# HGRN2 score products with a doubled first half of the scaled keys

### What does this kernel compute?

```python
def step(S, inp):                       # one chunk of 64 tokens
    qb, kb, vb, gb = inp
    b = jnp.cumsum(gb, axis=1)
    o_inter = jnp.einsum('bthk,bhkv->bthv', qb * jnp.exp(b), S)
    diff = jnp.where(causal, b[:, :, None] - b[:, None, :], -jnp.inf)
    att = jnp.einsum('bthk,bshk,btshk->btsh', qb, kb, jnp.exp(diff))
    o = o_inter + jnp.einsum('btsh,bshv->bthv', att, vb)
    k_dec = kb * jnp.exp(b[:, -1][:, None] - b)
    S = jnp.exp(b[:, -1])[..., None] * S + jnp.einsum('bshk,bshv->bhkv', k_dec, vb)
    return S, o
```

### Which lines change?

`ktil` gets 192 columns for each tile of 128 tokens. Columns 64 to 191 hold what the tile held before, and columns 0 to 63 hold a copy of columns 64 to 127. The first score product of a tile then loads columns 0 to 127 and writes all 128 partitions of its scores; the second loads columns 64 to 191, as many as before. VectorE makes the copy, one per half (128 partitions x 256 bf16), right behind the instruction that writes the keys, and waits for that one first. The transposes wait for the keys alone, the score products for the copy.

```diff
-            ktil = sa("ktil", [128, 1024], BF16)
+            ktil = sa("ktil", [128, 8, 192], BF16)
...
-                    ins = nc.tensor.transpose(out=pTr[:, t * 128:(t + 1) * 128], in_=ktil[:, lt * 128:(lt + 1) * 128], identity=identb[:, :])
+                    ins = nc.tensor.transpose(out=pTr[:, t * 128:(t + 1) * 128], in_=ktil[:, lt, 64:192], identity=identb[:, :])
...
-                pe.wait_ge(s_kk, QB[i, p, h, b])
+                pe.wait_ge(s_k2, QB[i, p, h, b])
...
-                    mm(pAtt[0:64, t * 128:t * 128 + 64], lhsT=ktil[:, c0:c0 + 64], rhs=qtil[:, c0:c0 + 64], start=True, stop=True)
-                    ins = mm(pAtt[:, t * 128 + 64:t * 128 + 128], lhsT=ktil[:, c0:c0 + 128], rhs=qtil[:, c0 + 64:c0 + 128], start=True, stop=True)
+                    mm(pAtt[:, t * 128:t * 128 + 64], lhsT=ktil[:, 4 * b + t, 0:128], rhs=qtil[:, c0:c0 + 64], start=True, stop=True)
+                    ins = mm(pAtt[:, t * 128 + 64:t * 128 + 128], lhsT=ktil[:, 4 * b + t, 64:192], rhs=qtil[:, c0 + 64:c0 + 128], start=True, stop=True)
...
-                stt(out=ktil[:, 512 * b:512 * b + 512], in0=X[2][:, :], scalar=-1.0, in1=X[3][:, :], op0=ALU.add, op1=ALU.mult).then_inc(s_kk, 1)
+                stt(out=ktil[:, 4 * b:4 * b + 4, 64:192], in0=tiles(X[2]), scalar=-1.0, in1=tiles(X[3]), op0=ALU.add, op1=ALU.mult).then_inc(s_kk, 1)
+                dve.wait_ge(s_kk, n)
+                cp(out=ktil[:, 4 * b:4 * b + 4, 0:64], in_=ktil[:, 4 * b:4 * b + 4, 64:128]).then_inc(s_k2, 1)
```

More of the change, by code:

```diff
@@ L475, in build @@
         FS = number((st,) + a for st, a in ORDER if st in ("qf", "q2"))
+        s_k2 = sem("key_twice")
         s_f, s_d1, s_scan, s_rec, s_mi, s_dc, s_m2, s_kk, s_qs, s_qt = sems(
@@ L1100, in qs, with tiles @@
                 nc.vector.tensor_tensor_scan(out=X[1][:, :], data0=X[2][:, :], data1=d1[:, :], initial=0.0, op0=ALU.mult, op1=ALU.max).then_inc(s_scan, 1)
+            def tiles(t):
+                return t[:, :].rearrange("p (c t) -> p c t", t=128)
             def halves(t):
```

### What did one profiled run look like?

How to read it: one execution, slowest core, us unless ns; L and a number is a source line. 1 busy time by engine, 2 the same in 40 slices (tenths; PEclk the granted TensorE clock), 3 DMA queues, 4 the chain that set the end, 5 groups by cost and what they waited for, 6 DMA issues and landing times.

```text
span 3648.9 us, 49869 instructions; the slowest of 8 cores (3599.7 to 3648.9 us)
## 1 busy us (share of the span) xinstructions
PE 2874.9 (79%) x14538; PEld 1307.7 (36%) x14538; DVE 2086.6 (57%) x3577; ACT 1488.6 (41%) x3340; POOL 665.8 (18%) x648
## 2 busy tenths in 40 slices
PE   4788779967888699736777786989677777779995
PEld 1344334423444244312333332444233333334442
DVE  4656456656655556546555545575556564455655
ACT  3545363234544362224444434522344444354213
POOL 1332110012322100112332311000122222110001
PEclk8899889988899899967888887999788888888786
DMA  4322335421423344252453342434134443424231
GB/s 92 63 50 44 71 49 76 67 41 25 74 38 59 61 65 71 39 132 63 114 125 90 101 97 50 79 69 76 28 84 119 111 107 96 88 42 78 56 59 47
DMA packets 84055, 264.17 MB, mean 72 GB/s; under 512 B 8784, under 2 KB 14928, under 8 KB 67408
## 3 DMA queue, kind: packets, MB, share of 16 engines
q0 software_dynamic: 26368, 159.43, 26.5%
q1 hardware_dynamic: 57424, 101.56, 9.3%
HBM read 371.80 MB, written 48.56 MB: 115 GB/s over the span
## 4 chain that ended last, share of the span: by engine, by line
PE 48%; DVE 18%; issue 12%; ACT 9%; DMA 6%; POOL 4%; SPq 1%; DVEq 1%; ACTq 0%; POOLq 0%
PE pR L780 11%; PE pR L705 11%; PE pR L603 6%; PE pR L769 6%; DVE hn L1085 4%; PE pR L575 4%; PE pR L731 3%; ACT SQ L842 2%; DVE C L1264 2%; DMA ss_out<-ssm 2%; PE pR L564 2%; DMA ssm<-st_in 2%; DMA hT<-xT 2%; PE pR L692 2%; ACT Sf L943 1%
## 5 line engine op out<-in xcount | busy, mean ns | idle before, releaser
L603 PE MATMUL pR<-w,hn 128*128 128x512 bf16 (+1 forms) x2176 | 544.7, 401 | 0.0
L705 PE MATMUL pR<-gT,w 128*128 128x512 bf16 x2048 | 525.8, 418 | 18.9 <-ACT gT L988 18.9
L780 PE MATMUL pR<-hn,w 128*128 128x512 bf16 x2048 | 492.1, 397 | 17.5 <-DVE C L1351 17.4
L731 PE MATMUL pR<-hn,w 128*128 128x512 bf16 x1024 | 292.5, 437 | 61.4 <-DVE hn L1085 61.4
L705 PEld LDWEIGHTS pR<-gT,w 128*128 128x128 bf16 x2048 | 210.3, 105 | 290.7 <-issue 124.6
L575 PE MATMUL pR<-hn,w 128*128 128x512 bf16 x1024 | 281.8, 427 | 39.2 <-DVE hn L1085 39.2
L603 PEld LDWEIGHTS pR<-w,hn 128*128 128x128 bf16 (+1 forms) x2176 | 213.7, 103 | 264.4 <-issue 75.4
L1249 DVE TENSOR_TENSOR hT<-hT,pR 128x512 f32<-128x512 f32 x256 | 172.9, 685 | 218.9 <-PE pR L705 218.7
L780 PEld LDWEIGHTS pR<-hn,w 128*128 128x128 bf16 x2048 | 202.4, 101 | 260.7 <-issue 98.7
L842 ACT ACTIVATE SQ<-hT 128x512 f32<-128x512 f32 (+1 forms) x288 | 168.2, 628 | 266.5 <-DVE hT L1249 141.5
L1433 POOL TENSOR_TENSOR SQ<-SQ 128x512 f32<-128x512 f32 (+1 forms) x108 | 140.9, 1305 | 741.3 <-ACT SQ L842 741.3
(11 more groups left out here) (180 smaller groups left out, 4519.1 us busy)
## 6 DMA issues: line engine op xcount, KB each, us to landing
w<-WAVZ POOLq DMA_DIRECT2D x32, 1024.0 KB, 10.4
w<-WO POOLq DMA_DIRECT2D x32, 1024.0 KB, 10.1
w<-WBUZ POOLq DMA_DIRECT2D x32, 1024.0 KB, 10.5
ssm<-st_in SPq DMA_DIRECT2D x128, 256.0 KB, 3.0
ss_out<-ssm SPq DMA_DIRECT2D x128, 256.0 KB, 3.1
w<-WAQF POOLq DMA_DIRECT2D x32, 512.0 KB, 6.2
w<-WG POOLq DMA_DIRECT2D x16, 1024.0 KB, 9.8
w<-WBV POOLq DMA_DIRECT2D x16, 1024.0 KB, 10.0
```

The costliest lines, as they stand in the source:

```text
L603: ins = mm(pp[0:M, :], lhsT=hn[:, kt, lt * 128:lt * 128 + M], rhs=w[:, kt, :], start=(kt == 0), stop=(kt == 7))
L705: ins = mm(pp[:, :], lhsT=w[:, a, (m % 4) * 128:(m % 4 + 1) * 128], rhs=gT[:, 8 * g + a, 512 * b:512 * b + 512], start=(a == 0), stop=(a = ...
L731: ins = mm(pp[:, :], lhsT=w[:, kt, (m % 4) * 128:(m % 4 + 1) * 128], rhs=hn[:, kt, c0:c0 + 512], start=(kt == 0), stop=(kt == 7))
L780: ins = mm(pp[:, :], lhsT=w[:, kt, off:off + 128], rhs=hn[:, kt, 512 * b:512 * b + 512], start=(kt == 0), stop=(kt == 7))
```

### How long did it take before?

| what | value |
|---|---|
| median time | 3618.93 us (3617.9 to 3623.2) |
| span of the profiled execution, slowest core | 3648.9 us |
| spans of the 8 cores | 3599.7 to 3648.9 us |
| PE (TensorE) busy | 2874.9 us, 79% |
| DVE (VectorE) busy | 2086.6 us, 57% |
| ACT (ScalarE) busy | 1488.6 us, 41% |
| POOL (GpSimd) busy | 665.8 us, 18% |
| chain that ended last | PE 48%, DVE 18%, issue 12%, ACT 9%, DMA 6%, POOL 4% |

### What was expected?

TensorE was taken to come nearest to setting the pace in the mixer stretches. From 3619 us, 25 us were taken off for shorter score products and 7 us added for the copy: 3601 us, range 3575 to 3622 us.

### Faster or slower?

The edit cost 1.2% of the run time.

The kernel got slower: 3662.24 us (3660.63 to 3668.17), beside 3621.06 us for the kernel before in the same rounds. The ratio is 1.0116, with a 95% interval of 1.0100 to 1.0132. That is 41 us more, outside the range of the prediction.

What follows compares the result with a forecast made beforehand.

Steps and rivals of the forecast that it cites:

- The burst: TensorE's score products: with equal loads eight take some 0.35 us in place of 1.13, 50 us of TensorE time.
- What the burst is worth: Mixer stretches: about half of TensorE's 50 us survives, 25 us; the rest turns into waits for state copies and masks.
- The price of the copy: VectorE, behind the keys: a short wait and the copy take 0.35 us together, 22 us in all.
- the way to the slower side: VectorE's copy waits for GpSimd's work on the same memory, delaying masks and state updates: about 3635 us; chance of slower 0.13.
- Where the copy stands: Mixer stretches: the copy hurts only where VectorE ends a wait, some third of the stretch, so 7 us.
- The clock: TensorE's clock, below full at 0.90 and 0.83: a denser TensorE may be granted less; no time given.

### Why was the prediction wrong?

The main cause: the 64 copies on VectorE, made right behind the keys, cost ten times what they were put at. In pass 0 each was stretched by GpSimd's work, nearly each lay on the chain of waits, and the wait that this gave TensorE also lowered its clock. With the copy alone, and score products as before, the kernel took 3692.47 us, 69 us more than the kernel before beside it (3623.27 us; ratio 1.0188). With the wide products and no copy (the scores within the first half of each tile left out) it took 3595.39 us (0.9918). With both, and the copies moved to places where VectorE waits, it took 3585.16 us (0.9903). With both as in the change it took 3662.24 us (1.0116). The two effects add up: 69 us for the copy less 28 us for the wide products make the 41 us that the change lost. The places, durations and clocks below are those of core 7.

- **The burst, right.** It was said that eight score products shrink from 1.13 to some 0.35 us once all loads are alike, 50 us in 64 bursts. They shrank to about 0.24 us, at a pitch of 0.03 us in place of 0.14. The Trainium skill, page "TensorE: Matmul & The Clock Gate", section "Weight-path perf modes", says that the fast weight load is used when 128 weights are loaded. These traces agree in so far as the pitch fell when the loads of 64 columns went.
- **What the burst is worth, about right in size but wrong in its place.** It was said that half of the 50 us survives, because TensorE comes nearest to setting the pace. In pass 0 it doesn't: the path of a head there runs over VectorE's reciprocals, key instructions and casts and ScalarE's copies, and with the wide products alone a head took 36.69 us, as before. The wide products alone gained 1.6 us up to the start of layer 3 of pass 0 and 27.8 us in the rest of the span. The 25 us that were forecast and the 28 us by the medians lie close together, but by luck: "half" was a judgement that named no pass, and nearly all of the gain is pass 1. TensorE's busy share, 79%, did not tell the two passes apart; the waits of one head would have.
- **The price of the copy, the step that failed.** It was put at 0.35 us with its wait, 22 us in all, of which 7 us count. Put in alone it cost 69 us, and on top of the wide products 67 us (3595.39 to 3662.24 us). The copies took 0.957 us in the mean, 61.2 us in all. The shortest took 0.20 to 0.23 us; in pass 0 they took 1.10 or 1.73 us, all 32 of them, because each began while GpSimd was working and ended some 0.08 us behind GpSimd's instruction. The Trainium skill, page "SBUF — State Buffer", section "Who interferes with whom", says that VectorE's copies can need a port pair that it shares with GpSimd, and that whoever comes second waits for the whole instruction. The traces agree for 50 of the 64 copies; 13 copies of pass 1 began inside a power of 128x5 numbers on GpSimd and took 0.23 us all the same. The prediction named this collision as the way to the slower side and priced it at 3635 us, which is still 27 us too low, and gave it 0.13. The kernel before already had the pattern in its trace: VectorE's product of 128x256 numbers, just ahead of the keys, took 1.80 us beside GpSimd's large product and 0.41 us elsewhere.
- **Where the copy stands, wrong.** It was said that the copy hurts in a third of the stretch. In pass 0 it hurt nearly every time: of the fourteen distances from one head to the next, twelve grew by 4.4 to 5.6 us. In the one followed it made 1.21 us between the first keys and the state update, and 1.84 us between the second keys and a cast of values. That cast is followed by ScalarE's copy of the transposed keys, for which TensorE waits. The wait for the copy itself, the one that the diff makes visible, cost nothing there: with the copy alone, for which nothing waited, a head still took 41.57 us.
- **The clock, seen with the wrong sign.** It was said that a denser TensorE may be granted less. With the wide products and no copy the mean granted clock was 0.887, beside 0.883 before. What happened with the copy is that TensorE stood idle for 4.10 us in the head followed (2.60 to 4.13 us in twelve heads), in place of 0.18 us (1.37 us at most), and then ran at 0.59 of full clock: eight products took 3.29 us in place of 1.89, and the way to the next state update grew by 1.95 us. Giving TensorE 16 useless products in that wait kept the clock at 1.00 and took the kernel from 3662.24 to 3648.18 us.

The head followed, from its first key instruction to the next head's, grew from 36.69 to 41.70 us: 3.05 us of copies, and 1.95 us in the step with the slow products, of which the useless products gave back 1.61. Up to the start of layer 3 of pass 0, after 16 heads, the core lost 73.2 us, 4.6 us a head; the rest of the span gave 20.8 us back; that leaves 52.4 us, and 41 us in the medians. The two numbers differ because a median is of the slowest core, and core 7 was the quickest one before.

Not fully settled: the later copies both avoid most of GpSimd's work and stand where VectorE waits. In pass 1 the place seems to have counted for more, by one execution of each: the 32 copies there took 21.6 us in place of 17.2, and yet the time behind the start of layer 3 of pass 0 was 8.7 us shorter than with the change. In pass 0 they took 9.0 us in place of 44.0 and also stood elsewhere; how much each gave alone was not tried.

### What carries over to other kernels?

An instruction of 0.2 us on an engine that is 57% busy can still take 1.1 to 1.7 us: look at what runs on GpSimd at the moment at which VectorE would start it, and put it where the trace shows VectorE waiting. Read what sets the pace stage by stage, over one turn of the loop, since the busy share of the whole run held two passes with different limits. And when a delay makes TensorE idle for microseconds, look at the granted clock behind the gap: the delay is paid there a second time.

### What was unexpected of the hardware?

- In the kernel after, on core 7, 50 of the 64 copies began during a GpSimd instruction and ended 0.07 to 0.09 us behind its end; 13 others also began during one, a power of 128x5 numbers, and took 0.23 us. With the copies moved, the shortest took 0.20 us and the longest 3.65 us.
- Idle gaps of 4.10 and 3.28 us in front of the same eight products were followed by a granted clock of 0.59 and 0.56; a gap of 0.18 us, and none, by 1.00. The length of the last gap does not say it alone: with the copy alone a gap of 1.77 us was followed by 3.35 us for the eight products, with the wide loads alone one of 2.08 us by 1.89 us.
- More work on TensorE made the kernel faster than the change without it: 256 products that nobody uses took 14 us off.
- One load of 64 columns beside one of 128 kept both at a pitch of 0.14 us; with 128 columns in both it was 0.03 us.
